# A two-layer decoder trunk on eight cores: the first chunks of a norm's sum of squares added on VectorE, the rest on TensorE

### Which function is being tuned?

```python
def rms_norm(x, g):
    xf = x.astype(jnp.float32)
    y = xf * lax.rsqrt(jnp.mean(xf * xf, axis=-1, keepdims=True) + EPS)
    return (y * g.astype(jnp.float32)).astype(x.dtype)

for l in range(DEPTH):
    h = rms_norm(x, mix_norm[l])
    ...
    merged = gates[..., :D_MODEL] * branch_a + gates[..., D_MODEL:] * branch_b
    x = x + merged @ w_out[l]
    h2 = rms_norm(x, ffn_norm[l])
    x = x + (jax.nn.silu(h2 @ w_gate[l]) * (h2 @ w_up[l])) @ w_down[l]
```

### What was edited?

Chunks below `bulk` (12 for `outs` in layer 0, 10 in layer 1, 8 for the last `downs` of layer 0, that is all chunks ahead of the tail order) no longer get a product of ones each. VectorE adds their bf16 squares in 32 bits in `rstd`, where 1/rms will later stand; at the last of them it writes the sum to a slot of the `sq` ring as bf16 ("hi"), and the rest, sum minus hi, to another ("lo"). TensorE multiplies hi and lo by ones, one group later than the chunk itself would have come, and then the chunks of the tail as before. The very first norm, of the input, is not changed.

```diff
@@ -85,18 +85,23 @@
 @dataclass
 class Norm:
 
+    bulk: int = 0
     stat: dict = field(default_factory=dict)
     rstd: dict = field(default_factory=dict)
     stt: dict = field(default_factory=dict)
 
 
-def plan_norm(outs, lag, per_out, per_next, need):
-
-
-    N = Norm()
+def plan_norm(outs, lag, per_out, per_next, need, bulk):
+
+
+
+    N = Norm(bulk=bulk)
     end = {}
     for i, (o, t) in enumerate(outs):
-        N.stat.setdefault(i + lag, []).append((o, t))
+        if o >= bulk:
+            N.stat.setdefault(i + lag, []).append((o, t))
+        elif o == bulk - 1:
+            N.stat.setdefault(i + lag + 1, []).extend([("hi", t), ("lo", t)])
         end[t] = i
     queue = []
     for t in sorted(end, key=lambda t: end[t]):
@@ -175,7 +180,8 @@
             return ([(o, t) for o in range(16 - n_tail) for t in range(self.nt)]
                     + [(o, t) for t in range(self.nt) for o in range(16 - n_tail, 16)])
 
-        self.outs = tail_order((4, 6)[l])
+        n_tail = (4, 6)[l]
+        self.outs = tail_order(n_tail)
         self.ffn = {p: [(a, t) for a in range(PCH) for t in range(self.nt)] for p in range(NPART)}
         self.ffn[0] = [(a, t) for t in range(self.nt) for a in range(4)] + [(a, t) for a in range(4, PCH) for t in range(self.nt)]
         plain = [(o, t) for o in range(16) for t in range(self.nt)]
@@ -186,10 +192,10 @@
         need = {}
         for i, (a, t) in enumerate(self.ffn[0]):
             need.setdefault(t, len(self.outs) + 2 * i)
-        self.ffn_norm = plan_norm(self.outs, 1, 3, 4, need)
+        self.ffn_norm = plan_norm(self.outs, 1, 3, 4, need, 16 - n_tail)
         if l == 0:
             n = len(self.downs[NPART - 1])
-            self.next_norm = plan_norm(self.downs[NPART - 1], 2, 2, 4, {0: n, 1: n + self.next_tile1, 2: n + self.next_first_q})
+            self.next_norm = plan_norm(self.downs[NPART - 1], 2, 2, 4, {0: n, 1: n + self.next_tile1, 2: n + self.next_first_q}, 8)
             self.next_norm_n = n
 
     def k(self, *rest):
@@ -247,6 +253,12 @@
     def stat(self, N, t, o):
         if (*N, t, "st") not in self.bank:
             self.take((*N, t, "st"), Ring([5 + t % 3]))
+
+    def squares(self, ring, N, t, o, norm):
+        self.sq[ring].take((*N, t, o))
+        if o == norm.bulk - 1:
+            self.sq[ring].take((*N, t, "hi"))
+            self.sq[ring].take((*N, t, "lo"))
 
     def slabs_of(self, L, name):
         k = L.k
@@ -334,7 +346,7 @@
             self.pair(L, br, o, t, self.pairb_all)
         for i, (o, t) in enumerate(L.outs):
             self.op(L, ("out", o, t), self.group)
-            self.sq[l].take((l, "ffn", t, o))
+            self.squares(l, (l, "ffn"), t, o, L.ffn_norm)
             for (so, st) in L.ffn_norm.stat.get(i, []):
                 self.stat((l, "ffn"), st, so)
         n = len(L.outs)
@@ -346,7 +358,7 @@
             for i, (o, t) in enumerate(L.downs[p]):
                 self.op(L, ("down", p, o, t), self.group)
                 if l == 0 and p == NPART - 1:
-                    self.sq[0].take((1, "mix", t, o))
+                    self.squares(0, (1, "mix"), t, o, L.next_norm)
                     for (so, st) in L.next_norm.stat.get(i, []):
                         self.stat((1, "mix"), st, so)
 
@@ -560,11 +572,12 @@
 
         def stat(N, t, o, n, src=None):
             name = (*N, t, "st")
-            if o == 0:
+            first = o == (0 if N == (0, "mix") else "hi")
+            if first:
                 bank_free(name)
             e.wait_ge(*C["sq", (*N, t, o)])
             e.matmul(out=pv(name)[:, 0:n], lhsT=ones_bf[:], rhs=(sqv(N, t, o)[:, 0:n] if src is None else src),
-                     start=(o == 0), stop=(o == NCH - 1)).then_inc(*C.up("pe_done", ("sqfree", (*N, t, o)), ("ps", name)))
+                     start=first, stop=(o == NCH - 1)).then_inc(*C.up("pe_done", ("sqfree", (*N, t, o)), ("ps", name)))
 
         def first_stats(t):
 
@@ -768,6 +781,7 @@
             e.wait_ge(*C["ps", name])
             if before:
                 e.wait_ge(*C["rstdfree", before])
+                e.wait_ge(*C["sqsum", (*N, t)])
             e.activation(out=dst, in_=pv(name)[:, 0:n], func=AF.Ln, bias=epst[:, 0:1], scale=1.0 / D).then_inc(
                 *C.up("act_done", ("bank", name)))
             e.wait_ge(*C.own("act_done"))
@@ -954,6 +968,26 @@
             e.wait_ge(*C["rstd", (*N, t)])
             e.scalar_tensor_tensor(out=dst, in0=src, scalar=gT[:, gcol + c:gcol + c + 1], in1=r, op0=ALU.mult, op1=ALU.mult).then_inc(
                 *C.up("dve_done", ("rstdfree", N), ("h", (*N, t), c)))
+
+        def square_sum(N, norm, t, o, acc):
+
+            if o >= norm.bulk or o == 0:
+                return
+            n = acc.shape[-1]
+            e.wait_ge(*C["sq", (*N, t, o)])
+            e.wait_ge(*C.own("dve_done"))
+            e.tensor_tensor(out=acc, in0=sqv(N, t, o)[:, 0:n], in1=sqv(N, t, 0)[:, 0:n] if o == 1 else acc, op=ALU.add).then_inc(
+                *C.up("dve_done", ("sqfree", (*N, t, o)), *([("sqfree", (*N, t, 0))] if o == 1 else [])))
+            if o == norm.bulk - 1:
+                ring = P.sq[int(N == (1, "ffn"))]
+                hi, lo = ((*N, t, x) for x in ("hi", "lo"))
+                for name in (hi, lo):
+                    e.wait_ge(*C["sqfree", ring.before[name]])
+                e.wait_ge(*C.own("dve_done"))
+                e.tensor_copy(out=sqv(N, t, "hi")[:, 0:n], in_=acc).then_inc(*C.up("dve_done", ("sq", hi)))
+                e.wait_ge(*C.own("dve_done"))
+                e.tensor_tensor(out=sqv(N, t, "lo")[:, 0:n], in0=acc, in1=sqv(N, t, "hi")[:, 0:n], op=ALU.subtract).then_inc(
+                    *C.up("dve_done", ("sq", lo), ("sqsum", (*N, t))))
 
         def mix_h(t, c):
 
@@ -1188,6 +1222,10 @@
                 e.tensor_tensor(out=xchunks(L.x_regions, o)[:, off:off + n], in0=pv(name)[:, 0:n], in1=xold(L, o)[:, off - base:off - base + n],
                                 op=ALU.add).then_inc(*C.up("dve_done", ("bank", name), ("xsum", k(-1, o, t)), ("xofree", k(o))))
                 ffn_h(i)
+                if i:
+                    po, pt = L.outs[i - 1]
+                    poff, pn = L.tt[pt]
+                    square_sum((l, "ffn"), L.ffn_norm, pt, po, rstd[:, poff:poff + pn])
             n_outs = len(L.outs)
             for p in range(NPART):
                 for i, (a, t) in enumerate(L.ffn[p]):
@@ -1216,6 +1254,9 @@
                     if last and l == 0:
                         for (st, c) in L.next_norm.stt.get(i, []):
                             mix_h(st, c)
+                        if i:
+                            po, pt = L.downs[p][i - 1]
+                            square_sum((1, "mix"), L.next_norm, pt, po, rstd[:, pt * 384:(pt + 1) * 384])
 
     def gpsimd_program(e):
         e.dma_start(out=cmb[:], in_=cb_in[:, :]).then_inc(*C.up("cmb_landed", "cmb", by=16))
```

### What did one profiled run look like?

The page is one execution under the profiler, slowest core; times in us unless marked ns, Lnnn a source line. Parts: engine busy times, 40 slices in busy tenths (PEclk is TensorE's granted clock), DMA queues, the critical chain, the costliest instruction groups (busy, mean ns, idle before and its releaser), DMA issues.

```text
span 3546.3 us, 48544 instructions; the slowest of 8 cores (3541.6 to 3546.3 us)
## 1 busy us (share of the span) xinstructions
PE 3454.3 (97%) x18660; PEld 1788.0 (50%) x18660; DVE 998.8 (28%) x2091; ACT 644.6 (18%) x1191; POOL 129.6 (4%) x249
## 2 busy tenths in 40 slices
PE   5899999999999999999999989999999999999999
PEld 2345556666666666666664334444444444444444
DVE  4553443224112112112126543432240211211112
ACT  3573221112000000000013671111120000000000
POOL 0000000000000000000000000000000000000000
PEclk9999999999999999999999999999999999999999
DMA  7234534454424333334345333364534442534434
GB/s 177 38 58 73 82 63 104 72 110 97 68 50 80 68 58 73 67 64 83 59 110 119 60 60 70 65 126 85 114 78 83 75 87 55 94 68 71 82 71 126
DMA packets 61455, 287.49 MB, mean 81 GB/s; under 512 B 6192, under 2 KB 21168, under 8 KB 38192
## 3 DMA queue, kind: packets, MB, share of 16 engines
q0 software_dynamic: 35280, 235.03, 37.8%
q1 hardware_dynamic: 25952, 49.36, 4.4%
HBM read 501.55 MB, written 17.83 MB: 146 GB/s over the span
## 4 chain that ended last, share of the span: by engine, by line
PE 93%; ACT 2%; issue 2%; DMA 1%; DVE 1%; SPq 0%; ACTq 0%; DVEq 0%; POOLq 0%
PE ps L558 84%; PE ps L600 6%; DMA sb_R<-x 1%; PE ps L566 1%; DVE sb_R L955 1%; DMA sb_wsl<-wts 1%; PE ps L658 1%; ACT sb_R L822 1%; PE ps L702 0%; ACT L878 0%; PE ps L707 0%; PE ps L696 0%; PE ps L640 0%; PE ps L718 0%; ACT sb_R L878 0%
## 5 line engine op out<-in xcount | busy, mean ns | idle before, releaser
L558 PE MATMUL ps<-sb_R,sb_wsl 128*128 128x384 bf16 (+1 forms) x12800 | 2382.3, 348 | 8.7 <-DMA sb_wsl<-wts 8.5
L558 PEld LDWEIGHTS ps<-sb_R,sb_wsl 128*128 128x128 bf16 x12800 | 1249.9, 98 | 1110.4 <-issue 22.4
L558 PE MATMUL ps<-sb_CR,sb_wsl 128*128 128x384 bf16 (+1 forms) x3520 | 655.7, 347 | 0.0
L558 PEld LDWEIGHTS ps<-sb_CR,sb_wsl 128*128 128x128 bf16 x3520 | 344.5, 98 | 302.6
L1200 DVE TENSOR_TENSOR sb_CR<-ps,sb_tm 128x384 bf16<-128x384 f32 (+1 forms) x220 | 134.3, 611 | 1131.5 <-PE ps L558 1131.5
L936 ACT ACTIVATE sb_tm<-ps 128x384 f32<-128x384 f32 (+1 forms) x220 | 117.3, 533 | 1637.6 <-PE ps L558 1632.5
L600 PE MATMUL ps<-sb_wsl,sb_R 128*128 128x512 bf16 x1392 | 338.3, 388 | 14.4 <-DVE sb_R L955 13.0
L1214 DVE TENSOR_TENSOR sb_R<-ps,sb_R 128x384 f32<-128x384 f32 (+1 forms) x320 | 195.4, 611 | 443.8 <-PE ps L558 393.6
L1230 POOL DMA_DIRECT2D sb_wsl<-wts x244 | 128.7, 528 | 3356.2 <-PE ps L558 2562.0
L600 PEld LDWEIGHTS ps<-sb_wsl,sb_R 128*128 128x128 bf16 x1392 | 132.2, 99 | 176.4 <-issue 45.4
L800 ACT ACTIVATE sb_tm<-ps 128x384 f32<-128x384 f32 (+1 forms) x160 | 85.3, 533 | 605.4 <-PE ps L558 601.7
(11 more groups left out here) (87 smaller groups left out, 816.5 us busy)
## 6 DMA issues: line engine op xcount, KB each, us to landing
sb_wsl<-wts POOLq DMA_DIRECT2D x180, 1024.0 KB, 10.3
sb_wsl<-wts POOLq DMA_DIRECT2D x64, 704.0 KB, 7.7
sb_CR<-x SPq DMA_DIRECT2D x16, 576.0 KB, 7.9
xs<-sb_R SPq DMA_DIRECT2D x48, 192.0 KB, 4.3
sb_CR<-xs SPq DMA_DIRECT2D x16, 512.0 KB, 8.9
out<-sb_R SPq DMA_DIRECT2D x32, 256.0 KB, 2.1
sb_wsl<-x SPq DMA_DIRECT2D x5, 960.0 KB, 12.0
sb_R<-x SPq DMA_DIRECT2D x4, 768.0 KB, 10.2
```

Source lines behind the costliest of these rows:

```text
L558: mm = e.matmul(out=pv(full)[:, 0:n], lhsT=lt, rhs=rh, start=(i == 0), stop=(i == len(pairs) - 1))
```

### What were the times without the change?

| | |
|---|---|
| median of the timed runs | 3550.02 us |
| lowest of them | 3549.05 us |
| the profiled execution | 3547.85 us, span of its slowest core 3546.3 us |
| TensorE matmuls busy | 3454.3 us, 97% of the span |
| VectorE busy | 998.8 us, 28% |
| ScalarE busy | 644.6 us, 18% |
| chain that ended last, by engine | PE 93%, ACT 2%, issue 2%, DMA 1%, DVE 1% |
| granted TensorE clock, mean of the cores | 0.993 to 0.995 |

### What did the forecast say?

The prediction took TensorE to bound the kernel where the change acts; removed products sum to 48 x 0.16 + 16 x 0.22 = 11.2 us, with up to 1 us allowed for late operations, giving 3539 us, range 3535 to 3546.

### What happened to the run time?

Run time stayed within half a per cent, down by 0.33%.

The changed kernel takes 3537.30 us, the kernel before 3549.05 us (medians of five executions each; over all nine of each they are 3538.12 and 3550.76). The ratio of the two is 0.9967, with a 95% interval of 0.9952 to 0.9982, so the kernel is about 0.3% or 11.75 us faster. In the profiled executions the median core's span goes from 3543.6 to 3532.7 us, 10.9 us less.

A forecast was written before the change was run, and what follows sets the result against it.

The forecast's parts named there:

- The price of a product: Output and last down projections: each removed product gives back 0.16 us (384 columns) or 0.22 us (512), 11.2 us in all.
- VectorE's work is free: One addition a group, about 0.56 us for 384 columns, fits into VectorE's 2.21 us of waiting in each 2.76 us period.
- Just in time: Tile's last bulk chunk: four VectorE operations take about 2.3 us (384 columns), TensorE asks after 2.6; up to 1 us allowed.
- The prediction's fear for the last down projection: Last down projection: VectorE falls behind where three tile ends follow each other (groups of 11 products); each costs about 1.8 us.
- The strongest way to the other side: Lo late at all eight tile ends, or VectorE behind at down groups: about 1.8 us each, time about 3553 us.

### Why was the prediction right?

**The cause.** VectorE now adds up the squares of each norm's first chunks, and TensorE multiplies only their sum by ones, split into two bf16 numbers, hi and lo. The kernel became 0.3% faster (ratio 0.9967, 3549.05 to 3537.30 us) because TensorE makes 64 products of ones less, each of which held it between two groups of matmuls; the three stages where they stood became 11.2 us shorter. With these products put back and all of VectorE's new work kept, the median span of cores 4 to 7 was 3547.7 us against 3544.6 of the kernel before; without them it is 3532.6 in the changed kernel. Nothing else in the change has a measurable part in the gain.

**The price of a product.** The prediction took it from the starts in the trace, 0.16 us for 384 columns and 0.22 us for 512, and not from the 0.33 us that a row states as one product's duration (that includes the time in the pipe). By stage that makes 4.8, 3.5 and 2.9 us, 11.2 in all, and the trace gives 4.8, 3.4 and 3.0 on core 4. The page "TensorE: Matmul & The Clock Gate" of the Trainium skill, in "Wait — 56ns, not 53.3ns?", gives the distance of two matmuls at the full clock as the columns over 2.4 GHz and about 2.5 ns more; an estimate by it is 162 and 216 ns. This trace agrees, with 0.16 and 0.22 us.

**VectorE's work is free.** The prediction put the additions into the 2.21 us for which VectorE waited in each group. VectorE became busy for 51.6 us more and still waits 1.38 us in each group. With this work cut to one column the median span of cores 4 to 7 was 3533.2 us where the changed kernel has 3532.6, and layer 0's stage took 124.8 us instead of 124.9, so the work costs nothing that these runs resolve. Chunks beyond the first ones were left to TensorE, and these are the groups in which VectorE also makes the normalised chunks, so the two never meet (in layer 0 on core 6 the last lo ends at 839.46 us and the first normalised chunk starts at 852.50).

**Just in time.** The prediction said that the last addition, hi and lo end about when TensorE asks for them one group later, and allowed 1 us for late ones. Lo is late once in eight tiles, by 0.1 to 0.2 us, at the first tile of layer 0's output projection. That it came out so close is in part luck, since two errors of the working cancel for 384 columns. It counted hi like an addition of 0.56 us, and hi takes 0.36; it left out that the addition of the old x starts 0.34 us after TensorE has begun what follows the group (752.30 to 752.64 in the kernel before). The prediction's fear for the last down projection, where three tiles end right behind each other, was half right: VectorE falls behind there, but lo is still done 0.4 us before TensorE asks for hi.

**What was mis-sized.** The strongest way to the other side, a late lo at each of eight tiles, was priced at 1.8 us a tile, which would have put the kernel 3 us above the kernel before (3553 us). When hi and lo were multiplied one group earlier, TensorE waited 2.35 us at each of layer 0's three tiles on core 4. The granted clock then fell to a mean of 0.67 over the next stretch of 5 us, and the next group took 4.4 us instead of 2.76. So a tile cost 4.3 us there, 3.8 in layer 1's projection and 0.5 in the last down projection, and the median span of cores 4 to 7 was 3553.3 us, 8.7 above the kernel before. (That this figure looks like the 3553 of the prediction is chance: spans of these cores lie about 5 us below the time of the slowest core.) The prediction had no term for the clock; as the change was made, the wait does not happen, and so the forecast held.

### What carries over to other kernels?

Where TensorE runs without a gap, a small product that sits between two groups costs the distance of the starts (here 0.16 us for 384 columns), and moving it to an engine that idles gives back just that: count the products and take the price from the starts. Here that sum came out within 0.2 us in each of three stages on cores 4 to 7. The new work must be free in the stage where it lands, and the result must be asked for late enough: here one group's distance made the difference between 12.0 us less and 8.7 us more than the kernel before, in the spans of cores 4 to 7. So place the reader one step later than the data seems to need.

### What did the runs show of the hardware that was not expected?

A wait of TensorE can cost nearly twice its length: with hi and lo multiplied one group earlier, layer 0's projection on core 4 lost 12.9 us to waits whose stated idle times add up to 7.1. After two waits of 2.01 and 0.34 us close together, the granted clock, 1.00 up to 829.35 us, was 0.50 from 831.35 to 833.35, which is 1.2 GHz of the 2.4, and a group of 16 products took 4.44 us instead of 2.76. The same waits did not always do this. On core 5, in the same run, one of the three groups of that stage was slow (3.94 us) and two were not, and in layer 1's projection its granted clock stayed at 1.00 in every stretch of 5 us from 2580 to 2610, where core 4 had 0.78 and 0.88 in two of them. What decides it stays open. The page "TensorE: Matmul & The Clock Gate" of the Trainium skill, in "What's actually happening", says that the throttled state is the default and that activity releases it; the rows here agree in that the clock fell after TensorE had been waiting and was back at 1.00 from 850 us, after 5 us in which it was busy without a gap.

In VectorE's chain of dependent operations about 0.1 us lies between one's end and the next one's start (832.60 to 832.70, 833.06 to 833.17), and an operation on one column still takes 160 ns.
